# Past probabilities turned by VectorE and small transfers instead of TensorE, first units in halves, memory values 512 columns wide

### What is the reference?

```python
x += 0.5 * swiglu(rms_norm(x, ffn1_norm[l]), w1, w3, w2)
h = rms_norm(x, mix_norm[l]) @ w_in               # a_u, a_v, b_q, b_k, b_v, c_q, gates
y_a = gelu(a_u) * chunk_spatial_gate(layer_norm(gelu(a_v)))
y_b = moba_attention(rope(b_q), k_all, v_all)     # sample: 1024 past keys in pages of 128, blocks of 256, best 3 and own
y_c = cross_attention(c_q, mem_k, mem_v)          # prompt: mk, mv = split(rms_norm(mem, mem_norm[l]) @ w_mem_kv)
x += (g_A * (y_a @ w_a) + g_B * (y_b @ w_b) + g_C * (y_c @ w_c)) @ w_o
x += 0.5 * swiglu(rms_norm(x, ffn2_norm[l]), ...)
```

### Which lines change?

- The eight transposes of past probabilities for each group and layer leave TensorE, and the copies out of PSUM leave ScalarE. Scores are stored with their columns reordered; after the exponential VectorE turns all 32x32 blocks of a group at once in place (`turn_blocks`), and SyncE moves the turned blocks to PT in 16 transfers of 32 rows of 1 KB (`move_blocks`), in its order of weight loads. The values wait for the transfers. `key_scores` sums from PSUM before it scales.
- The first three weight units are split into halves on ScalarE, VectorE and TensorE; the second piece of x is issued by ScalarE's queue.
- `mem_rows` takes two units at a time: half as many matmuls, 512 columns each. Both units come free together.
- The turn of the sample's new values (`vr2`) stands after unit 15, next to the key quads, instead of after unit 13.

```diff
-    for t in range(4):
+    for t in range(2):
         u += tile("w_mem_kv", t)
+    u += [tile("w_mem_kv", t)[h] for h in range(2) for t in (2, 3)]
...
+EARLY = 3
...
+    PT_by_seq = PT[:, 0:8, :].rearrange("p j m -> p (j m)").rearrange("p (e j m) -> p e j m", e=4, j=8)
+    S_by_rows = [S[:, g, 0:PAST].rearrange("p (r j k) -> p r j k", r=4, j=8) for g in range(2)]
...
-            if i:
+            if i >= EARLY:
                 pe.wait_ge(lo_done, i + 1)
...
-                if i == 0 and c == 0 and k % 2 == 0:
-                    pe.wait_ge(*((lo_done, 1) if k else (first_lo, 1)))
+                if i < EARLY and c == 0 and k % 2 == 0:
+                    pe.wait_ge(lo_done if k else first_lo, i + 1)
...
-        def mem_rows(s):
-
-            if tiles[s]:
-                pe.wait_ge(evac[s], tiles[s])
-            tiles[s] += 1
+        def mem_rows():
+
             for h in range(2):
                 i = unit[0]
-                pe.wait_ge(lo_done, i + 1)
+                a0, b0 = i % NH, i % NR
+                pe.wait_ge(lo_done, i + 2)
                 for t in range(2):
+                    if h == 0:
+                        pe.wait_ge(evac[t], tiles[t])
+                        tiles[t] += 1
                     for k in range(4):
                         a, b = mem_h[:, 4 * h + k, t * P:(t + 1) * P], mem_l[:, 4 * h + k, t * P:(t + 1) * P]
-                        w_h, w_l = whi[i % NH][:, k, :], wlo[i % NR][:, k, :]
+                        w_h, w_l = whi_all[:, a0:a0 + 2, k, :], wlo_all[:, b0:b0 + 2, k, :]
...
-                mm.then_inc(w_used, 1)
-                unit[0] += 1
+                mm.then_inc(w_used, 2)
+                unit[0] += 2
...
+            w_in_half(14)
+            w_in_half(15)
             claim(f"vr2.{L}")
...
-            w_in_half(14)
-            w_in_half(15)
             for i in range(4, 8):
                 keys(i)
...
             w_in_half(20)
-            pe.wait_ge(s_exp, 2 * L + 1)
-            probs_T(L, 0, "a", 0)
-            probs_T(L, 0, "b", 1)
             w_in_half(21)
-            probs_T(L, 0, "n", 2)
+            probs_T(L, 0)
...
-                    for part in "ab":
-                        drained(f"pT{part}{G}.{L}")
-                value_quad(L, Q_V + n, PT[:, j, :], f"oG{G}.{L}", j == 0, j == 7)
+                    pe.wait_ge(past_moved, 256 * (2 * L + G + 1))
+                value_quad(L, Q_V + n, PT_by_seq[:, :, j, :], f"oG{G}.{L}", j == 0, j == 7)
...
                 if n == 20:
-                    pe.wait_ge(s_exp, 2 * L + 2)
-                    probs_T(L, 1, "a", 0)
-                    probs_T(L, 1, "b", 1)
-                    probs_T(L, 1, "n", 2)
+                    probs_T(L, 1)
...
+            if n < EARLY:
+                for h, sem_ in ((0, first_hi), (1, hi_done)):
+                    act.activation(whi[n][:, 2 * h:2 * h + 2, :], wraw[n][:, 2 * h:2 * h + 2, :], ACT.Copy).then_inc(sem_, 1)
+                return
...
-            mem_tile(2, mvrow[:, :, 0:W])
+            hi(m + 8)
+            hi(m + 9)
             normal(2)
             normal(3)
-            mem_tile(3, mvrow[:, :, W:2 * W])
+            act.wait_ge(mem_first, L + 1)
+            tiles[0] += 1
+            act.activation(mvrow[:, 0, :], res[:, 0, :], ACT.Copy).then_inc(evac[0], 1)
+            hi(m + 10)
+            hi(m + 11)
+            done(m + 7)
+            tiles[1] += 1
+            act.activation(mvrow[:, 1, :], res[:, 2, :], ACT.Copy).then_inc(evac[1], 1)
...
+            def turn_blocks(G):
+
+                dve.wait_ge(s_exp, 2 * L + G + 1)
+                dve.transpose(S[:, G, 0:PAST], S[:, G, 0:PAST]).then_inc(past_turned, 1)
...
                 if n == 18:
                     new_probs(1)
+                    turn_blocks(1)
...
+        def move_blocks(L, G):
+
+            sp.wait_ge(past_turned, 2 * L + G + 1)
+            if G:
+                sp.wait_ge(quad_used, QUADS * L + Q_V + 8)
+            for e in range(4):
+                for r in range(4):
+                    sp.dma_start(PT_by_seq[32 * r:32 * r + 32, e, :, :], S_by_rows[G][32 * e:32 * e + 32, r, :, :])\
+                        .then_inc(past_moved, 16)
...
                 load(b + n)
+                if n == U_GA + 3:
+                    move_blocks(L, 0)
+                if n == step_unit(20) + NR - 1:
+                    move_blocks(L, 1)
```

More of the change, by code:

```diff
@@ L226, in layer @@
         u += [("kS0", 0), ("vr0", 2), ("vr1", 3), ("kS1", 1),
-              ("vr2", 2), ("newS", 2), ("nT", 2), ("kS2", 0), ("ln1", 3), ("ln2", 3), ("pTa0", 2), ("pTb0", 3),
-              ("pTn0", 1), ("kS3", 1), ("vn0", 2), ("vn1", 3), ("sgu01", 3)]
+              ("vr2", 2), ("newS", 2), ("nT", 2), ("kS2", 0), ("ln1", 3), ("ln2", 3), ("pTn0", 1), ("kS3", 1), ("vn0", 2), ("vn1", 3), ("sgu01", 3)]
         for n in range(HEADS + 2):
@@ L239, in layer @@
             u += [(f"PT{n - 1}", 1)] if 1 <= n <= HEADS else []
-        u += [("pTa1", 0), ("pTb1", 1), ("pTn1", 2), ("oT0", 0), ("oG1", 3), ("oT1", 0)]
+        u += [("pTn1", 2), ("oT0", 0), ("oG1", 3), ("oT1", 0)]
         return [(f"{n}.{L}", b) for n, b in u]
@@ L289, in sem @@
         return st.enter_context(nc.semaphore(name))
[L292 to L297, removed]
+    raw_at = room(NR * 4 * W * 4)
+    wraw_all = at("wraw", [P, NR, 4, W], F32, raw_at)
+    wlo_all = at("wlo", [P, NR, 4, W], F32R, raw_at)
+    whi_all = sb("whi", [P, NH, 4, W], F32R)
+    wraw, wlo = [wraw_all[:, u] for u in range(NR)], [wlo_all[:, u] for u in range(NR)]
+    whi = [whi_all[:, u] for u in range(NH)]
     x = sb("x_T", [P, KD, T])
@@ L393, in build @@
     nf_ready, mixh_ready, mixn_ready = sem("mix_norm_f32"), sem("mix_norm_hi"), sem("mix_norm_ready")
+    mem_first = sem("mem_rows_first_128")
     memsum_ready = sem("memsum_ready")
@@ L408, in build @@
     xg_ready, last_chunk = sem("x_gain_ready"), sem("last_tile_first_chunk")
+    past_turned, past_moved = sem("past_probs_blocks_turned"), sem("past_probs_blocks_moved")
     p_max, p_exp, p_nrm = sem("row_max"), sem("probs_exp"), sem("probs_normal")
@@ L492, in half @@
                 tiles[s] += 1
-            if i:
+            if i >= EARLY:
                 pe.wait_ge(lo_done, i + 1)
-            order = [(c, k) for k in range(kh) for c in range(2)] if ready else [(c, k) for c in range(2) for k in range(kh)]
+            order = [(c, k) for k in range(kh) for c in range(2)] if ready or i < EARLY else [(c, k) for c in range(2) for k in range(kh)]
             for c, k in order:
-                if i == 0 and c == 0 and k % 2 == 0:
-                    pe.wait_ge(*((lo_done, 1) if k else (first_lo, 1)))
+                if i < EARLY and c == 0 and k % 2 == 0:
+                    pe.wait_ge(lo_done if k else first_lo, i + 1)
                 if ready and c == 0:
@@ L513, in tile @@
                 half(s, h, nk, moving, n, ready=ready)
-        def mem_rows(s):
-            if tiles[s]:
-                pe.wait_ge(evac[s], tiles[s])
-            tiles[s] += 1
+        def mem_rows():
             for h in range(2):
                 i = unit[0]
-                pe.wait_ge(lo_done, i + 1)
+                a0, b0 = i % NH, i % NR
+                pe.wait_ge(lo_done, i + 2)
                 for t in range(2):
+                    if h == 0:
+                        pe.wait_ge(evac[t], tiles[t])
+                        tiles[t] += 1
                     for k in range(4):
                         a, b = mem_h[:, 4 * h + k, t * P:(t + 1) * P], mem_l[:, 4 * h + k, t * P:(t + 1) * P]
-                        w_h, w_l = whi[i % NH][:, k, :], wlo[i % NR][:, k, :]
+                        w_h, w_l = whi_all[:, a0:a0 + 2, k, :], wlo_all[:, b0:b0 + 2, k, :]
                         for j, (m_, w_) in enumerate(((a, w_h), (b, w_h), (a, w_l))):
-                            mm = pe.matmul(res[:, 2 * s + t, 0:W], m_, w_, start=h == 0 and k == 0 and j == 0,
-                                           stop=h == 1 and k == 3 and j == 2)
-                mm.then_inc(w_used, 1)
-                unit[0] += 1
+                            mm = pe.matmul(res[:, 2 * t, :].rearrange("p (u f) -> p u f", u=2), m_, w_,
+                                           start=h == 0 and k == 0 and j == 0, stop=h == 1 and k == 3 and j == 2)
+                    if h == 1 and t == 0:
+                        mm.then_inc(mem_first, 1)
+                mm.then_inc(w_used, 2)
+                unit[0] += 2
         def normed(k):
@@ L598, in value_quad @@
             for e in range(4):
-                mm = pe.matmul(bk(name)[32 * e:32 * e + 32, :], probs[:, 32 * e:32 * e + 32], page[b][e][:],
+                mm = pe.matmul(bk(name)[32 * e:32 * e + 32, :], probs[:, e, :], page[b][e][:],
                                start=begin, stop=end)
@@ L624, in mix @@
             tile(1, 8, mem_moving, n=MEM)
-            mem_rows(0)
-            mem_rows(1)
+            mem_rows()
             pe.wait_ge(mixn_ready, 4 * L + 4)
```

(52 more changed lines are left out.)

### Where does the old version spend its time?

How to read it: one execution, slowest core, us unless ns; L and a number is a source line. 1 busy time by engine, 2 the same in 40 slices (tenths; PEclk the granted TensorE clock), 3 DMA queues, 4 the chain that set the end, 5 groups by cost and what they waited for, 6 DMA issues and landing times. The chain is left out here.

```text
span 1482.5 us, 28801 instructions
## 1 busy us (share of the span) xinstructions
PE 1472.2 (99%) x12078; PEld 1422.0 (96%) x12078; DVE 908.2 (61%) x1214; ACT 700.2 (47%) x922; POOL 114.4 (8%) x193
## 2 busy tenths in 40 slices
PE   9999999999999999999999999999999999999998
PEld 8999999999888999999999999999998889999998
DVE  7676446676754776654566664566676547755543
ACT  6554335456643454443454443444575435544443
POOL 0000001240022000000000000012300210000000
PEclk9999999999999999999999999999999999999999
DMA  6555659796697544455544556597966955444553
GB/s 249 188 179 191 190 169 330 251 352 237 220 359 286 171 164 163 164 164 160 171 163 168 183 181 197 195 318 265 371 238 214 376 197 194 170 158 169 153 168 96
DMA packets 107601, 316.15 MB, mean 213 GB/s; under 512 B 13712, under 2 KB 13968, under 8 KB 107344
## 3 DMA queue, kind: packets, MB, share of 16 engines
q1 hardware_dynamic: 94752, 273.76, 54.1%
q0 software_dynamic: 12576, 40.51, 7.6%
q10 hardware_dynamic: 144, 0.05, 0.0%
HBM read 306.14 MB, written 5.77 MB: 210 GB/s over the span
## 5 line engine op out<-in xcount | busy, mean ns | idle before, releaser
L1222 DVE TENSOR_TENSOR wlo<-wraw,whi 128x1024 fp32r<-128x1024 f32 (+2 forms) x447 | 514.1, 1156 | 485.9 <-ACT whi L889 484.4
L504 PE MATMUL res<-norm_hi,whi 128*128 128x288 f32 x2176 | 650.3, 299 | 1.2 <-DVE wlo L1222 0.6
L889 ACT ACTIVATE whi<-wraw 128x1024 fp32r<-128x1024 f32 (+2 forms) x447 | 441.2, 993 | 432.8 <-PE res L504 346.3
L504 PE MATMUL res<-norm_lo,whi 128*128 128x288 f32 x2176 | 641.9, 295 | 0.0
L504 PE MATMUL res<-norm_hi,wlo 128*128 128x288 f32 x2176 | 639.9, 294 | 0.0
L504 PEld LDWEIGHTS res<-norm_hi,whi 128*128 128x128 f32 x2176 | 408.0, 188 | 15.3 <-issue 9.8
L504 PEld LDWEIGHTS res<-norm_hi,wlo 128*128 128x128 f32 x2176 | 409.6, 188 | 0.0
L504 PEld LDWEIGHTS res<-norm_lo,whi 128*128 128x128 f32 x2176 | 408.7, 188 | 0.3
L504 PE MATMUL res<-h_hi,whi 128*128 128x288 f32 x1024 | 304.3, 297 | 0.8 <-DVE h_lo L1710 0.8
L504 PE MATMUL res<-h_lo,whi 128*128 128x288 f32 x1024 | 302.1, 295 | 0.0
L504 PE MATMUL res<-h_hi,wlo 128*128 128x288 f32 x1024 | 301.3, 294 | 0.0
(11 more groups left out here) (224 smaller groups left out, 1046.8 us busy)
## 6 DMA issues: line engine op xcount, KB each, us to landing
wraw<-in_ffn_w SPq DMA_DIRECT2D x239, 512.0 KB, 3.5
wraw<-in_w_in SPq DMA_DIRECT2D x96, 512.0 KB, 5.7
wraw<-in_ffn_w SPq DMA_DIRECT2D x32, 384.0 KB, 3.2
page_Q<-in_cache_k POOLq DMA_DIRECT2D x48, 256.0 KB, 8.0
page_Q<-in_cache_k SPq DMA_DIRECT2D x40, 256.0 KB, 5.8
page_Q<-in_cache_v SPq DMA_DIRECT2D x40, 256.0 KB, 5.0
wraw<-in_w_mem_kv SPq DMA_DIRECT2D x16, 512.0 KB, 3.5
page_Q<-in_cache_v POOLq DMA_DIRECT2D x32, 256.0 KB, 6.8
```

The lines of the kernel that those rows point to most:

```text
L504: mm = pe.matmul(res[:, 2 * s + c, 0:n], w_, m_, start=begin and k == 0 and j == 0, stop=end and k == kh - 1 and j == 2)
L889: act.activation(whi[n % NH][:, 0:kh, :], wraw[n % NR][:, 0:kh, :], ACT.Copy).then_inc(hi_done, 1)
L1222: dve.tensor_tensor(wlo[n % NR][:, 0:kh, :], wraw[n % NR][:, 0:kh, :], whi[n % NH][:, 0:kh, :].bitcast(F32), ALU.subtract).then_inc(lo_don ...
```

### How long did it take before?

| | |
|---|---|
| time, median of 3 runs | 1485.04 us (1483.8 to 1485.38) |
| the profiled execution | 1484.12 us, its span 1482.5 us |
| TensorE busy | 1472.2 us, 99% of the span |
| VectorE busy | 908.2 us, 61% |
| ScalarE busy | 700.2 us, 47% |
| TensorE's granted clock | 0.999 of full speed |

### What was predicted before the run?

TensorE, busy for 1472.2 of 1482.5 us, was taken as the bound; savings of about 5.3 us in sum, less up to 1 us lost to the added transfers, gave 1480.2 us, range 1476.8 to 1485.0.

### Faster or slower?

Run time went up by 1.0%.

With the change the kernel takes 1500.72 us (median of 5 runs, 1499.41 to 1500.87), where it took 1485.04: the ratio is 1.0101, with a 95% interval of 1.009 to 1.0112. It is slower by about 15.7 us.

The account below looks back on a forecast made before the run.

Parts of the forecast that it names:

- a neighbouring danger: Before group 1's values: transfers landing late behind page and weight traffic, TensorE waiting some 5 us per layer, time near 1490 us.
- What leaves TensorE: Work taken off TensorE, chiefly 32 transposes over two groups and two layers, 3.5 us, plus savings in memory values.
- Eight transposes: Transposes of past probabilities leaving TensorE for each group and layer, about 0.11 us each; all 32 give 3.5 us.
- the change between kinds of matmul: Around one group, no more switching between kinds of matmul on TensorE, which may give 0.2 us more.
- Halved units and an earlier issue at the start: At the kernel's start, first weight units in halves and the earlier issue should return about 0.8 us.
- the waits of 0.36 and 0.44 us: At the start, lateness of unit 0's second half and of unit 1, beside restarts.
- The wider memory values: In the memory values, 96 matmuls of twice the width replace 192 of 256 columns, saving 0.5 to 1.2 us.
- I expect this to fit: Group 1's 16 transfers, from near 442 us, finish before its values near 453 us; up to 1 us lost over both layers.
- 16 issues at 0.42 us: On SyncE's queue for group 1, one issue takes 0.42 us, so 16 take 6.7 us before the last lands.
- the 1 us for that and all else: Allowance of up to 1 us over both layers, covering held-back weight loads and memory units that come free together.

### Why was the prediction wrong?

It forecast 1480.2 us, in a range of 1476.8 to 1485.0, and the kernel took 1500.72. It had named a neighbouring danger, transfers that land late behind page and weight traffic, with some 5 us of waiting in each layer and a time near 1490 us, and gave a slower kernel a chance of 0.09. The waits before group 1's values came to 4.33 and 5.24 us, near that price, but that is partly luck: with an eighth of the bytes 5.1 of these 9.6 us stayed, and the clock behind the waits and the loss from group 0's transfers were not in it.

**What leaves TensorE was sized rightly.** Eight transposes were taken as 0.88 us; unit by unit, 0.86 to 0.88 us left each time, so the 0.2 us more for the change between kinds of matmul did not show. Halved units and an earlier issue at the start were taken as 0.8 us and gave 0.81. This match is partly luck: the waits of 0.36 and 0.44 us are gone, but the first weight matmul came at 7.33 us instead of 6.81, behind a new wait of 0.99 us for the low part of its weights. The wider memory values were taken as 0.5 to 1.2 us over both layers and gave 0.50: a 512-column matmul steps by 0.23 us, two of 256 columns by 0.24.

With the turning put back on TensorE and all else of the change kept, the kernel took 1482.38 us, 2.5 us less than before. Part of a removed transpose is no gain: without group 0's, TensorE reached the next wait, for the normalised gating rows, sooner, and gave back 0.67 of 0.86 us there in layer 0. With only 4 of 16 transfers for each group, and so neither long wait, the kernel took 1481.48 us, 0.9 us less than with transposes, not 3.5.

**The step that failed is "I expect this to fit"**, with up to 1 us lost over both layers. For group 1 it took 16 issues at 0.42 us, read from a single load of x at the start, as 6.7 us from 442 us on, with the values due at 453. Measured:

- The issues took 10.69 us in layer 0, not 6.7: about 0.67 us each.
- They began at 444.88 us, when group 0's values had freed the buffer (their matmuls run from 442.85 us for 1.92 us). TensorE was by then 2.85 us later than before (442.85 against 440.00), from group 0's loss, so the start taken, 442 us, was right but for that.
- The landing, 4.0 us in the median and 4.3 for the last of this block, was left out.

Together the last bytes were there near 459.3 us, and TensorE had stood for 4.33 us. The 10.69 us of issues alone use up the 10.2 us between 444.88 us and the moment at which TensorE was ready, 455.1, so the wait is the landing. With either error alone the sum would have come near the 10.2 us, as an estimate: 6.7 us of issues and 4.3 of landing are 11.0, and 10.69 without a landing is 10.7.

**Group 0 had no price of its own.** The prediction said that the transfers hold back weight loads, and had the 1 us for that and all else. Group 0's values come much later, so its data was not urgent, but its place in the queue was. SyncE issues in order, so the 11.34 us of group 0's transfers held the next weight load until 345.77 us. ScalarE, also in order, waited for that unit 2.94 us with the sigmoid behind it that empties TensorE's result, and TensorE waited 2.15 us for the sigmoid. The loss is 3.86 and 3.71 us in the two layers.

**Three of the four long waits cost more than themselves.** Behind the waits of 2.15, 4.33 and 5.24 us the granted clock was 0.50 (1.2 GHz) for 3.4 us of busy TensorE, which costs another 1.7 us each. Behind layer 1's wait of 2.42 us it was 1.00. The prediction counted waits at their length.

**Main cause.** The 64 transfers of past probabilities are issued one by one, 16 in a block, from the same in-order queue as the weights, and a block takes 10.4 to 11.6 us, with 1 KB and with 128 bytes in a row alike. The turning by blocks and transfers cost 18.3 us against transposes on TensorE (1500.72 against 1482.38 us with the transposes put back and all else kept). With 4 of 16 transfers the kernel took 1481.48 us and neither wait remained. With all 16 but an eighth of the bytes a block still took 10.88 and 11.12 us in layer 0, and the kernel 1494.44 us. So most of the loss follows the number of issues, and 6.3 us of it the bytes, nearly all at group 1: their landing adds 4.5 us to the wait over both layers, and the clock behind it. With group 0's issues spread over four loads the kernel took 1493.63 us: 7.1 us came back without a byte less. The rest, 6.00 and 7.01 us before group 1's values, cannot be spread in the same way where it stands, since group 1's transfers need the buffer that group 0's values use until 444.8 us; a second buffer or another queue was not tried.

The Trainium skill, "DMA: Bandwidth & Descriptors", section "Issuing engines are not separate DMA queues", calls the sequencer's time to start a transfer usually small relative to the transfer. For one transfer this case agrees, 0.59 us in the median against a landing of 4.0 us; for sixteen in a row it does not, 10.69 us of issues against one landing.

### What carries over to other kernels?

Count small transfers by their issues, in the order of the queue that makes them: issues times the issue time measured in that stretch, plus one landing, against the gap between the release of their buffer and their use. Then look at what stands behind the block in the same queue, and at what stands behind that in the next engine's order, even where the moved data itself is not urgent. On a kernel whose TensorE is busy for 99% of the time, a route that frees 3.5 us of it must not bring one wait of a few us, since the clock behind the wait can cost another 1.7 us, as it did here three times.

### What was not expected of the hardware?

The issue of one of these transfers takes SyncE 0.52 to 1.6 us, with a median of 0.59 us, and a block of 16 took 10.88 us at 128 bytes per row and 10.69 us at 1 KB. On the same queue the issue of a weight load from HBM, 512 KB, takes 0.33 us in the median:

```profile
L1777 SPq DMA_DIRECT2D wraw<-in_w_in x96: 327/328/1320, 228.8 to 1218.6; - x96
```

What makes the issue of a small transfer the longer one was not tried.

The length of a wait alone did not decide the clock: after 2.15 us at 350 us, and after 1.63 us at the same place with an eighth of the bytes, it was granted 0.50, but after 2.42 us in layer 1 of the first of these kernels, and after 2.59 us before group 1's values in the second, it stayed at 1.00. What made the difference was not tried.
